# Two-layer macaron decoder trunk: last layer's halves divided at block 10 in place of 9, its first three weight chunks run tile by tile

**Trace summary.** The page is one execution under the profiler, slowest core; times in us unless marked ns, Lnnn a source line. Parts: engine busy times, 40 slices in busy tenths (PEclk is TensorE's granted clock), DMA queues, the critical chain, the costliest instruction groups (busy, mean ns, idle before and its releaser), DMA issues.

```text
span 2414.2 us, 48466 instructions; the slowest of 8 cores (2401.7 to 2414.2 us)
## 1 busy us (share of the span) xinstructions
PE 2341.3 (97%) x15664; PEld 1510.2 (63%) x15664; DVE 1450.2 (60%) x3083; ACT 809.1 (34%) x1827; POOL 652.1 (27%) x798
## 2 busy tenths in 40 slices
PE   6999999999999999999999999999999999989997
PEld 3566666655667666666666666766666776656664
DVE  5633456977656985733354337488656589573335
ACT  4311245433255443411131114643215644241114
POOL 1300223433224443300131113243313344340001
PEclk9999999999999999999999999999999999999999
DMA  8544335554435674444444444556444566354443
GB/s 214 94 71 66 66 64 88 78 79 81 70 58 97 99 100 65 76 68 69 66 76 76 73 72 70 82 84 98 74 64 70 87 103 106 55 127 69 68 68 99
DMA packets 145397, 198.75 MB, mean 82 GB/s; under 512 B 78080, under 2 KB 112000, under 8 KB 144512
## 3 DMA queue, kind: packets, MB, share of 16 engines
q0 software_dynamic: 66640, 159.93, 42.1%
q1 hardware_dynamic: 78512, 35.73, 7.2%
HBM read 329.83 MB, written 8.39 MB: 140 GB/s over the span
## 4 chain that ended last, share of the span: by engine, by line
PE 88%; DMA 3%; issue 3%; DVE 2%; POOL 2%; ACT 2%; SPq 0%; DVEq 0%; POOLq 0%; ACTq 0%
PE PS L469 88%; DMA s_PTs<-s_Pm 2%; POOL s_accb L550 1%; ACT s_sqb L527 1%; DMA s_X<-xT 0%; DVE PS L560 0%; POOL s_Pm L840 0%; DVE s_H L570 0%; POOL s_sqb L553 0%; POOL s_accb L546 0%; ACT s_Eb L834 0%; ACT PS L558 0%; DVE s_aT L611 0%; ACT L558 0%; DVE s_stm L608 0%
## 5 line engine op out<-in xcount | busy, mean ns | idle before, releaser
L469 PE MATMUL PS<-s_H,s_FW 128*128 128x384 bf16 (+1 forms) x8448 | 1340.8, 318 | 14.1 <-DVE s_H L570 7.9
L469 PEld LDWEIGHTS PS<-s_H,s_FW 128*128 128x128 bf16 x8448 | 825.0, 98 | 483.5 <-issue 27.5
L469 PE MATMUL PS<-s_aT,s_FW 128*128 128x384 bf16 (+1 forms) x4264 | 674.3, 316 | 12.0 <-DVE s_X L624 6.1
L469 PEld LDWEIGHTS PS<-s_aT,s_FW 128*128 128x128 bf16 x4264 | 413.2, 98 | 247.8 <-issue 22.0
L611 DVE TENSOR_TENSOR s_aT<-s_stm,PS 128x384 bf16<-128x384 f32 x528 | 278.9, 529 | 470.9 <-PE PS L469 459.6
L624 DVE SCALAR_TENSOR_TENSOR s_X<-PS,s_X 128x384 f32<-128x384 f32 (+1 forms) x776 | 402.1, 528 | 158.2 <-PE PS L469 154.7
L603 ACT ACTIVATE s_stm<-PS 128x384 f32<-128x384 f32 (+1 forms) x264 | 127.0, 482 | 701.5 <-PE PS L469 698.7
L469 PE MATMUL PS<-s_H,s_MW 128*128 128x384 bf16 (+2 forms) x1632 | 253.7, 313 | 0.0
L640 POOL DMA_DIRECT2D s_FW<-wdn x128 | 93.6, 731 | 573.3 <-PE PS L469 551.2
L632 POOL DMA_DIRECT2D s_FW<-wgu x176 | 98.7, 561 | 493.3 <-PE PS L469 456.5
L606 ACT ACTIVATE s_stm<-PS 128x384 f32<-128x384 f32 (+1 forms) x264 | 121.9, 464 | 290.6 <-PE PS L469 260.6
(11 more groups left out here) (74 smaller groups left out, 1147.5 us busy)
## 6 DMA issues: line engine op xcount, KB each, us to landing
s_FW<-wgu POOLq DMA_DIRECT2D x176, 512.0 KB, 5.9
s_FW<-wdn POOLq DMA_DIRECT2D x64, 384.0 KB, 5.4
s_FW<-wdn POOLq DMA_DIRECT2D x64, 320.0 KB, 4.6
s_MW<-win POOLq DMA_DIRECT2D x24, 512.0 KB, 5.6
s_MW<-wout POOLq DMA_DIRECT2D x16, 512.0 KB, 5.7
s_X<-xT SPq DMA_DIRECT2D x5, 1536.0 KB, 19.3
out<-s_X SPq DMA_DIRECT2D x6, 768.0 KB, 3.7
out<-s_X SPq DMA_DIRECT2D x6, 512.0 KB, 5.1
```

Of the source, the lines that this page charges most:

```text
L469: return lambda e: e.matmul(out(), lhsT=lhsT(), rhs=rhs(), start=start, stop=stop)
```

**Starting point.**

| | before |
|---|---|
| median of 3 runs | 2410.71 us (2408.41 to 2413.52) |
| profiled execution's own time | 2415.76 us |
| its span on the slowest core | 2414.2 us (cores 2401.7 to 2414.2) |
| PE busy | 2341.3 us, 97% |
| DVE busy | 1450.2 us, 60% |
| ACT busy | 809.1 us, 34% |
| POOL busy | 652.1 us, 27% |
| granted PE clock, by core | 0.994 to 0.997 |
| chain that ended last: PE matmuls | 88% of the span |

**Task.**

```
for l in range(2):
    x = x + 0.5 * swiglu(rms_norm(x), ffn1 weights)      # d_ff = 2816
    z = rms_norm(x) @ w_in                               # 1536 columns: q, k, v, gate u, gate v, pool
    y = concat(sliding_window_attention(q, k, v),        # window 128, banded blocks of 128, 8 heads, sinks
               gelu(u) * (tril(W_s) @ rms_norm(gelu(v)) + b),    # inside a block of 128 tokens
               (causal means over 2, 4, 8, 16 tokens - token) @ pool_w)
    x = x + y @ w_out
    x = x + 0.5 * swiglu(rms_norm(x), ffn2 weights)
return rms_norm(x)
swiglu(h) = (silu(h @ w_gate) * (h @ w_up)) @ w_down
```

**Patch.** The split becomes 9 in layer 0 and 10 in layer 1. The halves of layer 1's first FFN are then blocks 1 to 9 and 10 to 17 (9 and 8 blocks), those of its second FFN blocks 2 to 9 and 10 to 17 (8 and 8); attention handles 8 and 8 blocks in place of 7 and 9. The first half of layer 1's first FFN runs its first three weight chunks tile by tile. The first halves use the activation buffer from its first slot on. The last down projections are cut into tiles of 3, 2, 2 and 1 blocks in place of 3, 3, 2 and 1.

```
--- before.py
+++ after.py
@@ -24,7 +24,7 @@
 T = OWN + HALO
 NB = T // 128
 OWNB = HALO // 128
-SPLIT = 9
+SPLITS = [9, 10]
 HT = 9 * 128
 MXB = 3
 MXT = MXB * 128
@@ -474,7 +474,7 @@
         def tv(ap):
             return ap.rearrange("p (b t) -> p b t", t=128)
 
-        tiles0 = split_tiles(0, SPLIT) + split_tiles(SPLIT, NB)
+        tiles0 = split_tiles(0, SPLITS[0]) + split_tiles(SPLITS[0], NB)
         loads = []
         xsem = [P.new_dma_sem() for _ in tiles0]
 
@@ -580,7 +580,7 @@
                 norm_tile(a0, a1, gcol, lambda k, a0=a0, a1=a1: tv(H[:, k, a0 * 128:a1 * 128]),
                           lambda k, a0=a0, a1=a1: [rH[b][k] for b in range(a0, a1)], direct=direct, lag=lag)
 
-        def ffn(fid, hb0, b0, b1, mode, tail=None):
+        def ffn(fid, hb0, b0, b1, mode, tail=None, lead=0):
             tl = split_tiles(b0, b1)
 
             def gate_up(w, j, a0, a1):
@@ -646,8 +646,8 @@
             c0 = 0
             for G in QUARTERS:
                 j0 = 0
-                if fid == 0 and hb0 == 0 and c0 == 0:
-                    j0 = NWS
+                if lead and c0 == 0:
+                    j0 = lead
                     ws = [load_gu(j) for j in range(j0)]
                     for (a0, a1) in tl:
                         for j in range(j0):
@@ -888,7 +888,7 @@
 
             norm_half(zb0, zb1, l * 24 + 8)
             if not first:
-                src = SPLIT - 1 - l
+                src = SPLITS[l] - 1 - l
                 P.add("pool", [lambda e: e.tensor_copy(out=KP[:, 0, 0:128], in_=KP[:, 0, src * 128:(src + 1) * 128]),
                                lambda e: e.tensor_copy(out=KP[:, 1, 0:128], in_=KP[:, 1, src * 128:(src + 1) * 128]),
                                lambda e: e.tensor_copy(out=VP[:, 0, :, :], in_=VP[:, src, :, :])],
@@ -963,19 +963,21 @@
                                         nbytes=2048 * (t1 - t0)))
 
         for l in range(DEPTH):
-            norm_half(l, SPLIT, l * 24, direct=l == 0)
-            ffn(2 * l, 0, l, SPLIT, "silu")
+            sp = SPLITS[l]
+            fin = l == DEPTH - 1
+            norm_half(l, sp, l * 24, direct=l == 0)
+            ffn(2 * l, l, l, sp, "silu", lead=NWS if l == 0 else 3)
             consts_layer(l)
-            norm_half(SPLIT, NB, l * 24, lag=0.0 if l else 6.0)
-            ffn(2 * l, SPLIT, SPLIT, NB, "tanh")
-            mixer(l, l, SPLIT, l + 1, l, True)
-            norm_half(l + 1, SPLIT, l * 24 + 16)
-            ffn(2 * l + 1, 0, l + 1, SPLIT, "tanh")
-            mixer(l, SPLIT, NB, SPLIT, SPLIT - 1, False)
-            norm_half(SPLIT, NB, l * 24 + 16)
-            if l == DEPTH - 1:
-                final(split_tiles(OWNB, SPLIT))
-            ffn(2 * l + 1, SPLIT, SPLIT, NB, "silu", [(9, 12), (12, 15), (15, 17), (17, 18)] if l == DEPTH - 1 else None)
+            norm_half(sp, NB, l * 24, lag=0.0 if l else 6.0)
+            ffn(2 * l, sp, sp, NB, "tanh")
+            mixer(l, l, sp, l + 1, l, True)
+            norm_half(l + 1, sp, l * 24 + 16)
+            ffn(2 * l + 1, l + 1, l + 1, sp, "tanh")
+            mixer(l, sp, NB, sp, sp - 1, False)
+            norm_half(sp, NB, l * 24 + 16)
+            if fin:
+                final(split_tiles(OWNB, sp))
+            ffn(2 * l + 1, sp, sp, NB, "silu", tail=[(10, 13), (13, 15), (15, 17), (17, 18)] if fin else None)
         P.schedule()
         P.emit(finals)
         build_program.sim = P.sim
```

**Forecast.** The prediction took PE to bound the kernel, with its work unchanged. From 2410.7 us it subtracted 13.5 us for idle time and clock and 0.5 us for the tail, and added 3 us of costs: 2400 us, range 2392 to 2408.

**Effect.** Faster: a run takes 0.6% less time than it did.

| | before | after |
|---|---|---|
| median of 13 runs | 2413.52 us | 2398.5 us |
| ratio of after to before, 95% interval | | 0.994 [0.9926, 0.9953] |
| profiled execution: slowest core | 2414.2 us (core 5) | 2395.7 us (core 7) |
| mean of the eight cores' spans | 2406.7 us | 2390.4 us |
| PE busy, mean of the eight cores | 2339.1 us | 2334.0 us |

The change is faster by 0.6%, some 14.5 us (0.006 x 2413.5). The comparison leaves out runs in which the cores of a die were held at a lower clock.

A forecast was written before the change was run, and what follows sets the result against it.

The forecast's parts named there:

- That PE bounds the kernel and keeps its work: Whole kernel: PE is the limit and layer 1 keeps 33 FFN block passes, so only idle time and clock move.
- The hand-over to the last FFN half: End of layer 1's second mixer, norms too late: PE idle falls from 8.6 us to about layer 0's 2.4, saving 6.1.
- The stretch under the mixer itself: Layer 1's second mixer before the hand-over: 6.2 us of PE idle falls to about layer 0's 1.4, saving 4.9 us.
- The clock: Same two stretches of layer 1: PE clock of 0.91 and 0.99 recovers, saving some 2.5 us.
- The cost of a first mixer with eight attention blocks under eight FFN blocks: Layer 1's first mixer, before seven attention blocks under nine FFN blocks: loses some 1.5 us.
- The boundary between the layers: Start of layer 1: block 9's norm waits for layer 0's last FFN, mostly hidden by 96 matmuls; costs 1.5 us.
- the way to a slower kernel that the prediction named: Layer boundary: norm idles PE a whole 18 us while only 11 us are saved; near 2418 us, slower chance 0.05.
- That the tile by tile start brings something of its own: Start of layer 1, the experiments' rival: this start or the buffer slots bring gain, ratio 0.998 or lower; no chance given.
- The tail: Last down projections at the kernel's end, retiled: saves perhaps 0.5 us.

**Why the prediction was right.**

The prediction was 2400 us, from 2392 to 2408, and faster with a chance of 0.82; measured were 2398.5 us and a ratio of 0.994 [0.9926, 0.9953]. That it came within 1.5 us is in part luck: it forecast a gain of 10.7 us from a kernel at 2410.7 us, and measured were some 14.5 us from 2413.5 us. The main cause is the one that it named: in the last layer, nine attention blocks lay under a second-FFN half of only seven blocks, and the new division gives eight under eight. Idle PE time from 1840 to 2150 us fell from 15.5 to 5.2 us as the mean of the eight cores, by 10.3 us; PE's busy time for the same 15664 matmuls fell by 5.1 us besides. Mean spans fell by 16.3 us, and these two make up 15.4 of it. With the old division and everything else of the change kept, the ratio was 1.0014 [0.9984, 1.0043] and the hand-over idled 8.9 us: without the new division there is no gain.

- **That PE bounds the kernel and keeps its work** held: the same matmuls in the same shapes, PE 97% busy in both profiles.
- **The hand-over to the last FFN half**, forecast to save 6.1 us by the likeness to layer 0, saved 8.8 us (9.4 to 0.6 us). Layer 0 was the wrong measure in one respect: it has nine attention blocks under eight FFN blocks. With one attention block of the last layer done twice, so nine under eight there too, the hand-over idled 3.0 us, near layer 0's 2.4 us. With eight under eight the last norm's matmul comes 32.2 us ahead of the FFN half that needs it, and almost nothing is left. Before, it came 5.6 us ahead: PE waited 4.0 us for POOL's sums before the norms' matmuls, 2.0 us for the norms' products and 2.3 us for FFN results to be added to x (core 5).
- **The stretch under the mixer itself**, forecast to save 4.9 us (4.8 by its own rows, 6.16 - 1.36), was mis-sized: 1.5 us as the mean of the cores (6.1 to 4.6 us). The sum of this term and the one before held, 11.0 us forecast and 10.3 us measured, because their errors cancel. One core after the change still idles 7.6 us there, before one idled 8.5 us. Taking the slowest core's row for a forecast hid this spread. On that one core 5.6 of the 7.6 us are waits for the transposed probabilities.
- **The clock**, forecast at some 2.5 us, was undersized. The granted clock rose from 0.9953 to 0.9969 as the mean of the cores, which by estimate is 0.0016 x 2340 = 3.7 us of the 5.1 us. The remaining 1.4 us were not traced.
- **The cost of a first mixer with eight attention blocks under eight FFN blocks**, forecast at 1.5 us, did not appear: from 1300 to 1840 us PE idled 4.5 us in place of 5.5.
- **The boundary between the layers**, forecast at 1.5 us, cost 0.3 us. Block 9 now waits for layer 0's last FFN, but three weight chunks tile by tile put 96 matmuls of the other two tiles first. On core 7 they last from 1239.9 to 1256.4 us, and the norm's products end at 1255.7 us: 0.7 us to spare. Without this start PE stood still for 9.43 us, the clock then cost 2.1 us more, and the ratio to the kernel before was 0.9987 [0.9975, 0.9999]: 11.3 us of the gain were lost. So the way to a slower kernel that the prediction named, PE held up at this boundary by a whole norm of 18 us, was real: with this start it did not open, and without the start it cost 11 us.
- **That the tile by tile start brings something of its own** is refuted: under the old division, with the start kept, the ratio was the 1.0014 above.
- **The tail**, the last down projections, now in tiles of 3, 2, 2 and 1 blocks, forecast to save 0.5 us, saved next to nothing: in the last 60 us of each core's span PE idles 15.5 us before and 15.4 us after, as the mean of the cores.

Which half of the rebalancing counts was tried by changing attention alone. Of the 15.5 us of idle time from 1840 to 2150 us, 11.5 us were left with eight attention blocks under the old seven FFN blocks, and the kernel was no faster (2416.45 and 2415.83 us). With nine under the new eight, 6.7 us were left, at a ratio of 0.9952 [0.9934, 0.9969]. By idle time the added FFN block (an estimate of some 30 us: 2015.1 us of FFN matmuls before, over 68 passes of a block) is worth two to four times the attention block taken away.

**What to carry to other kernels.**

When one stage's long dependency chain is laid under another stage's matmuls, compare their lengths stage by stage and read in the trace how far ahead the last norm comes of the matmuls that want it: 5.6 us was too little here and 23 us was nearly enough. Moving one block across a division cost no matmuls here, but it moved a dependency too: look for the half that now waits for something that had been long done, and give it other tiles' work to stand behind, as many matmuls as the chain lasts. Price an idle gap on PE with the clock that follows it. And where the slowest core is the metric, look for what that core alone waits for: here a wait of 4 to 6 us for one DMA of attention, which neither kernel avoids.

**What the runs showed of the hardware.**

The clock's share of one gap is worth counting. In the kernel with the new division but without the tile by tile start, PE had run at full clock (1.00), then stood still for 9.43 us; the granted clock was 0.57 in the next 5 us, where 18 matmuls ran in place of 33, and 1.00 again in the 5 us behind them. The lower level is 1.2 GHz, half of 2.4 GHz. The gap cost 2.1 us more than its length on that core, about a fifth. On the other seven cores the 56 matmuls behind the same gap took 10.85 to 11.99 us in place of 9.24 us (at 0.165 us each), so 1.6 to 2.8 us more. The Trainium skill, TensorE: Matmul & The Clock Gate, section Why this matters for your kernels, shows a loop in which an idle PE falls to half its clock while it waits for a DMA; this trace agrees, for a wait for a norm on DVE.

A releaser in the trace can be the second of two. In the same kernel PE's record of that gap names a POOL sum of the next norm, ended at 1254.82 us, because that norm's matmul stands first in PE's order; the products on DVE that the tile behind it needed ended at 1254.96 us. Only the two engines' own rows tell this.
